# mLSTM and retention outputs token-major, with the head norm by bn_stats and transposes back; the mLSTM denominator as a value column; latent squares added on VectorE

### Which function is being tuned?

```python
def _head_norm(x, g, n_heads):
    xf = x.astype(jnp.float32).reshape(b, s, n_heads, w // n_heads)
    mu = jnp.mean(xf, axis=-1, keepdims=True)
    var = jnp.mean(jnp.square(xf - mu), axis=-1, keepdims=True)
    return ((xf - mu) * lax.rsqrt(var + NORM_EPS)).reshape(b, s, w) * g

# mLSTM
den = jnp.sum(qk, axis=-1) + e_inter * jnp.einsum('bhcjd,bhcd->bhcj', q, n_prev)
h = num / jnp.maximum(jnp.abs(den), jnp.exp(-m_j))[..., None]
y_mlstm = jax.nn.sigmoid(mo) * _head_norm(h_ml, mlstm_norm_g, MLSTM_HEADS)
# retention
y_ret = jax.nn.silu(rg) * _head_norm(h_rt, ret_norm_g, RET_HEADS)
merged = (gate[:, :, 0] * (y_mla @ w_br_mla) + gate[:, :, 1] * (y_mlstm @ w_br_mlstm)
          + gate[:, :, 2] * (y_ret @ w_br_ret))
```

### What does the change do?

The mLSTM and retention value products are turned round: the weights (scores) are the stationary operand, so that tokens come out on partitions. The mLSTM values get one more column, set to 1, whose product is the denominator; the floor for it is turned to a column together with the input-gate row. The head norm is taken per token by bn_stats and bn_aggr, and sixteen transposes per layer bring the normalised rows back to feature-major, where gain and gate are applied. The spread of rows over partitions loses its second half (the floor), and the latents' squares are added on VectorE so that one matmul per latent group remains. PSUM banks, SBUF places and waits are laid out anew to fit.

```diff
-            def norm_std(n):
-
-                act.wait_ge(h_vars, l * 4 + (n + 1))
-                if n:
-                    act.wait_ge(h_scaled, l * 4 + n)
-                act.activation(ht_rs[:, :], ps[:, BANK[f"{'mr'[n // 2]}_var{n % 2}"], :], ACT.Sqrt,
-                               scale=1.0 / DH, bias=C("eps", 1)).then_inc(h_std, 1)
+            def head_std(g):
+
+                act.wait_ge(h_var, l * 4 + (2 * g + 2))
+                act.activation(hsd[:, 2 * g:2 * g + 2, :], hmv[:, 2 * g:2 * g + 2, :, 1], ACT.Sqrt,
+                               bias=C("eps", 1)).then_inc(h_std, 1)
...
-            def ml_out(h):
-
-                bank = ps[:, BANK[f"mpv{h}"], :]
-                floor = bc[:, h % 2, SEQ:]
-                dve.wait_ge(ml_summed, l * 4 + (h + 1))
-                stt(floor, bank[:, SEQ:], -1.0, ALU.mult, floor, ALU.max).then_inc(den_step, 1)
-                dve.wait_ge(den_step, l * 12 + (3 * h + 1))
-                dve.tensor_tensor(floor, bank[:, SEQ:], floor, ALU.max).then_inc(den_step, 1)
-                dve.wait_ge(den_step, l * 12 + (3 * h + 2))
-                dve.reciprocal(floor, floor).then_inc(den_step, 1)
-                dve.wait_ge(den_step, l * 12 + (3 * h + 3))
-                dve.tensor_tensor(ht[:, h // 2, (h % 2) * SEQ:(h % 2 + 1) * SEQ], bank[:, 0:SEQ], floor,
-                                  ALU.mult).then_inc(h_ready, 1)
-
-            def center(n):
+            def ml_scale(n):
+
+                for i in range(2):
+                    den = ps[:, BANK[f"mpv{2 * n + i}"], DH::SEQ]
+                    dve.wait_ge(ml_summed, l * 4 + (2 * n + i + 1))
+                    stt(hq[:, n, i, :], den, -1.0, ALU.mult, a_col[:, 1, :, 2 * n + i], ALU.max).then_inc(den_step, 1)
+                for i in range(2):
+                    den = ps[:, BANK[f"mpv{2 * n + i}"], DH::SEQ]
+                    dve.wait_ge(den_step, l * 8 + (4 * n + i + 1))
+                    dve.tensor_tensor(hq[:, n, i, :], den, hq[:, n, i, :], ALU.max).then_inc(den_step, 1)
+                dve.wait_ge(den_step, l * 8 + (4 * n + 4))
+                dve.reciprocal(hq[:, n, :, :], hq[:, n, :, :]).then_inc(den_inv, 1)
+                dve.wait_ge(den_inv, l * 2 + (n + 1))
+                for i in range(2):
+                    num = halves(ps[:, BANK[f"mpv{2 * n + i}"], :])[:, :, 0:DH]
+                    dve.tensor_tensor(halves(hn[:, n, i * SEQ:(i + 1) * SEQ]), num,
+                                      hq[:, n, i, :].unsqueeze(2).broadcast_to([P, TT, DH]), ALU.mult)\
+                       .then_inc(h_scaled, 1)
+
+            def head_rows(n, k):
+
+                return hn[:, n, k * DH:(k + 1) * DH] if n < 2 else ps[:, BANK[f"rpv{n - 2}"], k * DH:(k + 1) * DH]
+
+            def measure(n):
+
+                if n < 2:
+                    dve.wait_ge(h_scaled, l * 4 + (2 * n + 2))
+                else:
+                    dve.wait_ge(rt_summed, l * 2 + (n - 1))
+                for k in range(4):
+                    dve.bn_stats(hst[:, n, k, :], head_rows(n, k)).then_inc(h_stats, 1)
+                for k in range(4):
+                    dve.wait_ge(h_stats, l * 16 + (4 * n + k + 1))
+                    last = dve.bn_aggr(hmv[:, n, k, :], hst[:, n, k, :])
+                last.then_inc(h_var, 1)
+
+            def head_invert(g):
+
+                dve.wait_ge(h_std, l * 2 + (g + 1))
+                dve.reciprocal(hsd[:, 2 * g:2 * g + 2, :], hsd[:, 2 * g:2 * g + 2, :]).then_inc(h_rstd, 1)
+
+            def head_norm(n):
+
+                dve.wait_ge(h_rstd, l * 2 + (n // 2 + 1))
+                for k in range(4):
+                    last = dve.tensor_scalar(hn[:, n, k * DH:(k + 1) * DH], head_rows(n, k), hmv[:, n, k, 0:1],
+                                             hsd[:, n, k:k + 1], ALU.subtract, ALU.mult)
+                last.then_inc(h_ready, 1)
+
+            def gate_out(n):
 
                 p = n % 2
-                dve.wait_ge(h_means, l * 4 + (n + 1))
-                stt(ht[:, p, :], ps[:, BANK[f"{'mr'[n // 2]}_mean{p}"], :], -1.0 / DH, ALU.mult, ht[:, p, :],
-                    ALU.add).then_inc(h_centred, 1)
-                dve.wait_ge(h_centred, l * 4 + (n + 1))
-                if n:
-                    dve.wait_ge(h_vars, l * 4 + n)
-                dve.tensor_tensor(ht_sq[:, :], ht[:, p, :], ht[:, p, :], ALU.mult).then_inc(h_squared, 1)
-
-            def normalise(n):
-
-                p = n % 2
-                dve.wait_ge(h_std, l * 4 + (n + 1))
-                dve.reciprocal(ht_rs[:, :], ht_rs[:, :]).then_inc(h_rstd, 1)
-                dve.wait_ge(h_rstd, l * 4 + (n + 1))
+                dve.wait_ge(h_turned, l * 4 + (n + 1))
+                dve.wait_ge(mo_ready if n < 2 else rg_ready, l * 2 + (p + 1))
+                if n >= 2:
+                    dve.wait_ge(y_lo, l * 6 + (n + 1))
                 for i in range(2):
                     part = slice(i * SEQ, (i + 1) * SEQ)
-                    last = stt(ht[:, p, part], ht[:, p, part], par_col(l, "ml_g" if n < 2 else "rt_g", 2 * p + i),
-                               ALU.mult, ht_rs[:, part], ALU.mult)
-                last.then_inc(h_scaled, 1)
-                dve.wait_ge(mo_ready if n < 2 else rg_ready, l * 2 + (p + 1))
-                dve.wait_ge(h_scaled, l * 4 + (n + 1))
-                dve.tensor_tensor(ht[:, p, :], ht[:, p, :], flat((mo if n < 2 else rg)[:, 2 * p:2 * p + 2, :]),
-                                  ALU.mult).then_inc(h_gated, 1)
+                    last = stt(hy[:, p, part], ps[:, BANK[f"hT{n}"], part], par_col(l, "ml_g" if n < 2 else "rt_g", 2 * p + i),
+                               ALU.mult, (mo if n < 2 else rg)[:, 2 * p + i, :], ALU.mult)
+                last.then_inc(h_gated, 1)
                 dve.wait_ge(h_gated, l * 4 + (n + 1))
-                split_y(n + 2, ht[:, p, :])
+                split_y(n + 2, hy[:, p, :])
...
+                dve.wait_ge(lat_squared, l * 3 + (i + 1))
+                c, more = ((0, 1), (0, 2), (3, 4))[i]
+                dve.tensor_tensor(lat_sq[:, c, :], lat_sq[:, c, :], lat_sq[:, more, :], ALU.add).then_inc(lat_added, 1)
...
-            ml_out(0)
-            ml_out(1)
+            ml_scale(0)
...
-            center(0)
             args(2)
             args(3)
             weigh(2)
             weigh(3)
+            measure(0)
             dve.wait_ge(w_used, done_no(m0 + 17))
             for t in range(TT):
                 dve.tensor_copy(rv[:, t, :], ps[:, BANK[f"rv{t}"], :]).then_inc(v_copied, 1)
             lo(m0 + 21)
 
-            ml_out(2)
-            ml_out(3)
+            ml_scale(1)
             ret_probs(0)
             ret_probs(1)
             lo(m0 + 22)
-            normalise(0)
-
-            center(1)
-            ret_out(0)
+            measure(1)
             ret_probs(2)
             ret_probs(3)
             lo(m0 + 23)
-
-            center(2)
+            measure(2)
             lo(m0 + 24)
-            normalise(1)
-            ret_out(1)
-
+            head_invert(0)
+            head_norm(0)
+            measure(3)
             lo(m0 + 25)
+            head_norm(1)
 
             for b in range(3):
                 turn = l * 3 + b
                 for h in range(2):
                     lo(m0 + 26 + 6 * b + 3 * h)
                     if b == h == 0:
-                        center(3)
-                        normalise(2)
+                        head_invert(1)
+                        head_norm(2)
+                        head_norm(3)
                     lo(m0 + 27 + 6 * b + 3 * h)
-                    if b == h == 0:
-                        normalise(3)
+                    if b == 0:
+                        gate_out(2 * h)
+                        gate_out(2 * h + 1)
...
+            def token_values(outs, weights, v):
+
+                pe.matmul(outs[0], weights[:, 0:P], v[0], start=True, stop=True)
+                pe.matmul(outs[1], weights[:, P:SEQ], v[0], start=True, stop=False)
+                return pe.matmul(outs[1], weights[:, SEQ:384], v[1], start=False, stop=True)
+
             def ret_values(p):
                 for i in range(2):
                     pe.wait_ge(rt_probs, l * 4 + (2 * p + i + 1))
-                    last = values(ps[:, BANK[f"rpv{p}"], i * SEQ:(i + 1) * SEQ], rv, 2 * p + i, pt[:, i, :])
+                    outs = [ps[:, BANK[f"rpv{p}"], (2 * i + t) * DH:(2 * i + t + 1) * DH] for t in range(TT)]
+                    cols = slice((2 * p + i) * DH, (2 * p + i + 1) * DH)
+                    last = token_values(outs, pt[:, i, :], [rv[:, t, cols] for t in range(TT)])
...
-                values(out[:, 0:SEQ], ml_v, h, weights)
-                pe.matmul(out[:, SEQ:], ones, weights[:, 0:SEQ], start=True, stop=False)
-                pe.matmul(out[:, SEQ + P:], ones, weights[:, SEQ:384], start=False, stop=True).then_inc(ml_summed, 1)
-
-            def spread(h):
```

(175 more changed lines are left out.)

### Where does the old version spend its time?

The page is one execution under the profiler, slowest core; times in us unless marked ns, Lnnn a source line. Parts: engine busy times, 40 slices in busy tenths (PEclk is TensorE's granted clock), DMA queues, the critical chain, the costliest instruction groups (busy, mean ns, idle before and its releaser), DMA issues.

```text
span 1338.4 us, 19320 instructions
## 1 busy us (share of the span) xinstructions
PE 1325.7 (99%) x8369; PEld 1190.4 (89%) x8369; DVE 931.4 (70%) x1010; ACT 654.5 (49%) x670; POOL 69.1 (5%) x59
## 2 busy tenths in 40 slices
PE   8999999999999999999999999999999999999998
PEld 8888889998999988888898888899889999988886
DVE  6566577999965666555675555879999656665555
ACT  5444447584543354444454444546746443544442
POOL 0397000000000000000000000000000000000000
PEclk9999999999999999999999999999999999999999
DMA  8755555533455555555555555546334555455552
GB/s 287 240 189 189 189 185 162 190 119 102 143 173 189 179 169 189 189 189 188 166 181 189 190 189 190 164 159 198 118 116 146 178 183 187 158 189 189 189 189 95
DMA packets 180340, 234.84 MB, mean 175 GB/s; under 512 B 7905, under 2 KB 154977, under 8 KB 180129
## 3 DMA queue, kind: packets, MB, share of 16 engines
q1 hardware_dynamic: 179872, 231.78, 52.8%
q0 software_dynamic: 240, 1.71, 0.4%
q10 hardware_dynamic: 144, 0.13, 0.1%
HBM read 232.56 MB, written 1.05 MB: 175 GB/s over the span
## 4 chain that ended last, share of the span: by engine, by line
PE 94%; DVE 3%; ACT 2%; issue 0%; DMA 0%; DVEq 0%
PE ps L1412 21%; PE ps L1401 21%; PE ps L1325 10%; PE ps L1327 10%; PE ps L1326 10%; PE ps L1400 9%; PE ps L1390 5%; PE ps L1404 1%; DVE wlo L804 1%; PE ps L1347 1%; PE ps L1359 1%; PE ps L1581 1%; ACT whi L506 1%; PE ps L1599 1%; PE ps L1619 1%; PE ps L1629 1%
## 5 line engine op out<-in xcount | busy, mean ns | idle before, releaser
L804 DVE TENSOR_TENSOR wlo<-raw,whi 128x2048 fp32r<-128x2048 f32 (+1 forms) x218 | 491.9, 2273 | 171.3 <-ACT whi L506 171.0
L506 ACT ACTIVATE whi<-raw 128x2048 fp32r<-128x2048 f32 (+1 forms) x218 | 413.0, 1896 | 250.0 <-DMA raw<-ffn_w_gate 108.2
L1401 PE MATMUL ps<-xpair,whi 128*128 128x512 f32 x1216 | 422.1, 396 | 0.0
L1400 PE MATMUL ps<-xpair,wlo 128*128 128x256 f32 x1064 | 296.7, 279 | 0.0
L1325 PE MATMUL ps<-xpair,whi 128*128 128x256 f32 (+1 forms) x928 | 265.8, 286 | 0.0
L1327 PE MATMUL ps<-xpair,wlo 128*128 128x256 f32 (+1 forms) x928 | 262.5, 283 | 0.0
L1326 PE MATMUL ps<-xpair,whi 128*128 128x256 f32 (+1 forms) x928 | 262.5, 283 | 0.0
L1401 PEld LDWEIGHTS ps<-xpair,whi 128*128 128x128 f32 x1216 | 220.3, 188 | 42.6
L1400 PEld LDWEIGHTS ps<-xpair,wlo 128*128 128x128 f32 x1064 | 200.6, 189 | 6.9
L1326 PEld LDWEIGHTS ps<-xpair,whi 128*128 128x128 f32 (+1 forms) x928 | 177.2, 191 | 1.3 <-issue 1.0
L1325 PEld LDWEIGHTS ps<-xpair,whi 128*128 128x128 f32 (+1 forms) x928 | 177.3, 191 | 1.2 <-DVE wlo L804 0.5
(11 more groups left out here) (231 smaller groups left out, 1657.0 us busy)
## 6 DMA issues: line engine op xcount, KB each, us to landing
raw<-w_in SPq DMA_DIRECT2D x60, 1024.0 KB, 5.1
raw<-ffn_w_down SPq DMA_DIRECT2D x44, 1024.0 KB, 4.8
raw<-ffn_w_gate SPq DMA_DIRECT2D x43, 1024.0 KB, 5.2
raw<-ffn_w_up SPq DMA_DIRECT2D x43, 1024.0 KB, 5.2
raw<-w_br SPq DMA_DIRECT2D x12, 1024.0 KB, 5.0
raw<-w_out SPq DMA_DIRECT2D x8, 1024.0 KB, 4.9
raw<-mla_w_uq SPq DMA_DIRECT2D x4, 576.0 KB, 3.9
raw<-mla_w_ukv SPq DMA_DIRECT2D x2, 1024.0 KB, 4.9
```

Source lines behind the costliest of these rows:

```text
L506: act.activation(whi[:, n % RING, 0:size_of(n)], raw[:, n % RING, 0:size_of(n)], ACT.Copy).then_inc(w_hi, 1)
L804: dve.tensor_tensor(w_low(n), raw[:, n % RING, 0:size_of(n)], whi[:, n % RING, 0:size_of(n)].bitcast(F32), ALU.subtract).then_inc(w_lo, 1)
L1400: pe.matmul(ps[:, bank, 0:SEQ], wl[:, kk, cols], xhi[:, kk, :], start=False, stop=False)
L1401: last = pe.matmul(ps[:, bank, :], wh[:, kk, cols], xpair[:, kk, :, :], start=kk == 0, stop=kk == KC - 1)
```

### How fast was the old version?

| | |
|---|---|
| time, median of 3 runs | 1340.91 us (1340.87 to 1341.2) |
| profiled execution | 1340.68 us |
| its span in the trace | 1338.4 us |
| PE busy | 1325.7 us (99%) |
| VectorE busy | 931.4 us (70%) |
| ScalarE busy | 654.5 us (49%) |
| mean granted TensorE clock | 0.999 |
| chain that ended last | PE 94%, DVE 3%, ACT 2% |

### What was expected?

TensorE was taken to bound the kernel, with VectorE nearly as full. Net PE savings of 10.7 us a layer, 21 us for two layers, less about 1 us of waits, gave 1320 us, range 1316 to 1327 us.

### What happened to the run time?

Faster: a run takes 1.5% less time than it did.

The kernel after takes 1320.41 us (1320.27 to 1320.64, 4 runs) against 1340.92 us before: ratio 0.9845, interval 0.9834 to 0.9857. That is 20.5 us less.

The account below looks back on a forecast made before the run.

Parts of the forecast that it names:

- The PE sum: Per layer, from distances between starts: 12.5 us of products removed, 1.8 us of sixteen transposes added, net 10.7 us; 21 us for two.
- new short waits: Loss set against the PE sum: nearly all of it was to show, less about 1 us of such waits.
- the value products stay as they were: In the mixer, the value products were to stay at three times 128 or 129 columns.
- PE time saved there counts only if VectorE gives time back in the same stretch: First layer's mixer, 20 us stretch: TensorE busy 20.00 us, VectorE 19.45 us, so VectorE must get lighter too.
- VectorE's relief: Eight wide reciprocals, 20 us a layer, shrink to few columns; statistics, normalisation and latent adds give perhaps half back, off the path.
- The strongest way to the other side: VectorE, waiting for transposes in its weight-split loop, falls behind; PE waits over 10 us a layer, ending near 1345 us.

### Why was the prediction right in its time and wrong on VectorE?

The main cause of the outcome is that TensorE's program became shorter, and that TensorE was the engine without room: its busy time fell by 20.0 us, the span by 20.0 us, the measured time by 20.5 us (1340.92 to 1320.41).

**The PE sum: right, within 5%.** The forecast counted 12.5 us of products removed per layer and 1.8 us of transposes added, net 10.7 us a layer, 21 us in all, less about 1 us. Its terms were put back one group at a time in the kernel after (1320.41 us). With PE time of the 512-column products of the means and variances back, it took 1333.93 us: 13.5 us for two layers, forecast 13.8. With that of the denominators and of the second halves of the spreads, 1328.87 us: 8.5 us, forecast 8.6. With the latents' products undone, 1322.90 us: 2.5 us, forecast 2.6. With every transpose done twice, 1323.68 us: 3.3 us, forecast 3.6. The transposes were priced a little high because that price, 0.11 us each, was taken from the recorded end of six; by starts six take 0.58 us (271.12 to 271.70), 0.10 us each. So 13.5 + 8.5 + 2.5 - 3.3 = 21.2 us, of which 20.5 arrived.

**The part that did not arrive: the size came out, the reason did not.** The forecast set aside about 1 us for "new short waits". About 0.7 us is missing, but there is no new wait: in the mixer PE waits for the same three things as before (two results of the attention branch's softmax and one of the rotation), 2.1 us in all after and 2.2 before. That the size was near is luck. Two terms that the forecast did not price are seen in the traces. First, PE now also turns the denominator's floor into columns, two more tiny products a layer, and all four now stand behind a wait for the softmax (times on the two traces' own clocks). Before:

```profile
282.10 0.60 PE L1733 MATMUL ps<-cst,row_i 4*128 4x4 f32 x4
...
289.56 0.52 PE L1574 MATMUL ps<-cst,sc 128*128 128x128 f32 x3 [0.56 <-DVE sc L1031]
289.92 1.88 PE L1619 MATMUL ps<-rows_all,cst 128*128 128x512 f32 x4
```

After:

```profile
287.79 0.52 PE L1590 MATMUL ps<-cst,sc 128*128 128x128 f32 x3 [0.50 <-DVE sc L1028]
288.24 0.60 PE L1756 MATMUL ps<-cst,row_i 4*128 4x4 f32 x4
288.70 0.58 PE L1756 MATMUL ps<-cst,rows_all 4*128 4x4 f32 x4
...
289.60 1.03 PE L1642 MATMUL ps<-rows_all,cst 128*128 128x256 f32 x4
```

From the start of the latents' product to the first spread it is 59.29 us before (230.63 to 289.92) and 58.28 us after (231.32 to 289.60), 1.01 us less, where the latents' products alone became 1.29 us shorter (1.97 to 0.68 us). That is 0.28 us lost in the first layer, and counted in the same way as much in the second. Second, the forecast let the value products stay as they were; turned round, a head's take about 0.67 us where they took 0.65, which over eight heads a layer makes up to 0.3 us for two layers. Both were read from starts and not tried alone, so how the missing part divides is not shown; the four runs of the kernel after alone differ by 0.37 us.

**"PE time saved there counts only if VectorE gives time back in the same stretch": wrong.** This step took a VectorE that is nearly always busy for a second bound. With eight wide reciprocals per layer put back on VectorE and everything else as in the kernel after, VectorE was busy 76.89 of 80 us in the first layer's stretch, more than the 75.50 us of the kernel before, and the kernel took 1320.25 us; PE had no wait more. The same reciprocals on top of the products of the means and variances gave 1333.96 us against 1333.93 us without them. The whole gain came with some 20 us a layer of VectorE's relief taken back. High occupancy was no limit because VectorE works ahead: with the reciprocals back it still ended the weight splits that PE began to use between 329 and 379 us 8 to 16 us before their use. The kernel before had told as much: PE waited there 2.6 us in all for other engines in a whole execution, and a second bound would have had to show in those waits.

**VectorE's relief: mis-sized.** The forecast took 20 us a layer from the reciprocals and gave about half back. VectorE's busy time fell by 931.4 - 889.6 = 41.8 us, 20.9 us a layer: what came in (statistics of 0.28 us and 0.15 us a head and token tile, normalisation of 0.34 to 0.40 us, adds of 0.43 us, the scaling by the denominator and the gating) is about 36 us for two layers by the traces' groups of instructions, and it was paid for by some 37 us of other work that went with the reciprocals: the steps of the division, the centring, the squaring, the copies and the old gain and gating. The forecast did not count these. Since VectorE does not bound the kernel, the error did not reach the time.

**The strongest way to the other side** was that VectorE, waiting for the transposes inside its loop of splits, falls behind and PE waits by over 10 us a layer, near 1345 us. It did not come. After the change VectorE is idle between splits behind the transposes, waiting for ScalarE's high parts (2.79 us before the split at 368 us), and PE does not wait:

```profile
361.93 1.28 DVE L973 SCALAR_TENSOR_TENSOR merged<-ps,gate 128x512 f32<-128x512 f32 x2
363.13 2.28 DVE L801 TENSOR_TENSOR wlo<-raw,whi 128x2048 fp32r<-128x2048 f32 x1
368.20 2.29 DVE L801 TENSOR_TENSOR wlo<-raw,whi 128x2048 fp32r<-128x2048 f32 x1 [2.79 <-ACT whi L510]
```

### What carries over to other kernels?

Where one engine is busy all the time and waits for nobody, price the change in that engine's distances between starts and add up; here 20.5 us came of a sum of 21.4. Before calling another nearly full engine a second bound, look at who waits for it: VectorE at 96% of a stretch, working ahead of its user, cost nothing, and neither did 20 us a layer added to it. Sums over partitions by a matrix of ones are dear in plain f32: a column of ones beside the values brought the sum inside products that took 0.67 us a head, with or without the column, where a separate product took 0.65; and a norm taken per token with transposes back (1.6 us of PE a layer) replaced 6.8 us of ones products, on a VectorE that had room for the statistics.

### What did the runs show of the hardware?

- A plain-f32 product of 512 columns costs 0.85 to 0.86 us of PE, an fp32r one of 512 columns 0.23 us (303.87 to 304.10; seven in a row 1.58 us, 302.74 to 304.32): about 3.8 times, though the trace shows the plain-f32 product as two records. The Trainium skill, "FP8 and Floating Point Precision", section "TensorE Precision Notes", says that true FP32 takes 4 passes through the array; if an fp32r product is counted as one pass, an estimate by that page puts the ratio at 4, and the trace is close to it, but not at it.
- A 129th column is not seen as a step: three products of 129 columns take 0.67 us, three of 128 also 0.67 us (339.63 to 340.30 in the kernel with the ones products back).
- Transposes of 128 x 128 f32 follow one another every 0.10 us with a recorded duration of 0.272 us; doing 32 more of them took 3.3 us, 0.10 each. The Trainium skill, "TensorE: Matmul & The Clock Gate", section "Part 4: PE-mode transpose", gives about 275 ns for one in a kernel (for bf16); the trace agrees with it as a recorded duration, and the run shows that it is not the price of one in a row. The granted clock of the stretch with the first of them, 340 to 360 us, was 1.00, the 2.4 GHz level.
- VectorE's reciprocal of 128 x 512 took 3.35 us and of 128 x 256 1.75 us, about 6.5 to 6.8 ns a column. At 512 columns that is five times a plain two-operand operation of the same size (0.69 us). One of four columns took 0.18 us.
